# A head's bias in the prompt attention: an operand of the steps that read the scores, in place of a matrix product

## The chip, the cores and the metric

The kernel runs on one core of one Trainium2 chip. The metric is the device time of one launch in microseconds (us). A core has five engines that work side by side, each through its own list of instructions in order, and they wait for one another by semaphores: TensorE (PE; its weight loads are shown as PEld), VectorE (DVE), ScalarE (ACT), GpSimd (POOL) and SyncE (SP), which issues transfers. TensorE writes to PSUM, eight banks of 512 fp32 columns by 128 partitions; the other engines read PSUM and work in SBUF.

## What is computed

One inference step of a one-layer decoder: normalisation with conditioning, a projection, two kinds of attention (stick-breaking attention and gated linear attention), an output projection, an MLP and a last norm, for a prompt of 1024 tokens and eight samples of eight new tokens. The change lies in the stick-breaking attention over the prompt, eight heads of 64:

```python
z = einsum("bqhd,bkhd->bhqk", q, k) * (64 ** -0.5) + bias[None, :, None, None]
causal = k_pos[None, :] < q_pos[:, None]
log_stay = where(causal, log_sigmoid(-z), 0.0)
log_after = cumsum(log_stay, axis=3, reverse=True) - log_stay
w = where(causal, exp(log_sigmoid(z) + log_after), 0.0)
out = einsum("bhqk,bkhd->bqhd", w, v)
```

`bias` is one number for each head. The softplus of z, which is -log_stay, is computed as max(z, 0) + ln(1 + exp(-|z|)).

## The kernel before

The program is a sequence of stages. `stage_prompt_attention` (L1106 on) is the stage of the change; its engine lists are written out by hand, with no planner: each engine's function loops over steps s, and the order of the calls in it is the order on that engine.

Heads go in four pairs. The queries of a pair are cut into two blocks of 512 (c = 1, then 0), the keys into tiles of 128 (j, from the last to the first). `BLOCKS` lists the twelve units of a pair: for c = 1 the key tiles 7 to 0, for c = 0 the tiles 3 to 0. A unit is one key tile against one block of queries, for both heads. Queries that lie wholly before the key tile are left out, so the units at the diagonal are 128, 256, 384 and 512 columns wide and the others 512. Units of up to 256 columns are worked on with both heads in one instruction (`halves`), wider ones with one instruction a head. Scores lie with keys on the partitions and queries along the columns, in three pairs of PSUM banks used in turn (`Z`, NZ = 3); SBUF buffers also come in threes.

For unit u the work is:
- TensorE, `score` (L1198): the product of keys and scaled queries for each head (L1207; an fp32 product is recorded as two instructions a head), then for each head a product of a row tile holding the bias (high and low part, `ops.bias`) with ones (L1210), and at the diagonal a product that adds the causal mask (L1216). The last of them raises `s_z`.
- ScalarE, `chain` (L1275): Abs out of PSUM (L1280), Exp (L1283) and Ln (L1286) in SBUF.
- VectorE, `softplus` (L1310): max(z, 0) plus the logarithm (L1315), a copy rounded to fp32r, `sh` (L1320), and what the rounding left, `sl` (L1322).
- TensorE, `subtract_later` (L1219): subtracts from the scores the sum over later keys, out of `sh` (L1225), `sl` (L1226) and the carry of earlier units (L1231); and `carry` (L1235), four products (L1242, L1244) that add the unit to the running sums in bank 6.
- ScalarE, `carry_hi` (L1294): the running sums rounded (L1299); VectorE, `carry_lo` (L1324): what the rounding left (L1330).
- ScalarE, `weights` (L1288): Exp out of PSUM (L1292); TensorE, `multiply` (L1248): weights times values (L1258) into bank 7.

In step s TensorE's order is subtract and carry of unit s - 2, score of unit s, multiply of unit s - 3. ScalarE's is weights and carry of unit s - 2, then the chain of unit s. VectorE's is softplus of unit s - 1 for the first head, the carry of unit s - 2, softplus of unit s - 1 for the second head; after the last unit of a block it also copies the output (L1337, L1339). Before its loop VectorE splits the biases into high and low part and writes them into the row tile (`bias_rows`, L654 to L663). The queries and keys of a pair are loaded while the pair before it is worked on and scaled by GpSimd (L635).

Of the kernel before, what the change touches and what calls it, by code (L numbers as in the profile page):

```python
# [16 lines left out]
ALU = mybir.AluOpType  # L17
ACT = mybir.ActivationFunctionType

P = 128  # L20
# [567 lines left out]
class PairOperands:  # L588
# [5 lines left out]
    def __init__(self, g, ctx):  # L594
        sb = lambda *a: g.sb(*a, ctx=ctx)
        self.g = g
        self.ones = sb("pa_ones", [P, 512], F32R)
        self.tri = sb("pa_negtri", [P, P], F32R)
        self.pick = sb("pa_pick", [P, 2, P], F32R)
        self.spread = sb("pa_spread", [P, 2, P], F32R)  # L600
        self.b = sb("pa_bias", [P, HEADS])
        self.b_hi = sb("pa_bias_hi", [P, HEADS], F32R)
        self.made = sb("pa_tri_made", [P, P])
        self.loaded = [g.sem(f"pa_qk{i}_loaded") for i in range(2)]
        self.scaled = g.sem("pa_q_scaled")
        self.s_v = g.sem("pa_v_loaded")
        self.s_b = g.sem("pa_bias_loaded")
        self.s_bz = g.sem("pa_bias_zeroed")
        self.s_bd = g.sem("pa_bias_rows_done")
        self.s_c = g.sem("pa_constants")  # L610

    def streamed(self, ctx):
        g = self.g
        sb = lambda *a: g.sb(*a, ctx=ctx)
        self.q = [sb(f"pa_q{i}", [P, TP]) for i in range(2)]
        self.k = [sb(f"pa_k{i}", [P, TP]) for i in range(2)]
        self.later = [sb(f"pa_later{i}", [P, 512], F32R) for i in range(2)]
        self.v = sb("pa_v", [P, NT, SB])
        self.bias = sb("pa_bias_rows", [P, HEADS, P], F32R)

    def load_bias(self, sp):
# [32 lines left out]
    def bias_rows(self, dve):  # L654
        dve.wait_ge(self.s_b, 16)
        dve.tensor_copy(self.b_hi[:], self.b[:]).then_inc(self.s_bd, 1)
        dve.wait_ge(self.s_bd, 1)
        dve.tensor_tensor(self.b[:], self.b[:], self.b_hi[:].bitcast(F32), ALU.subtract).then_inc(self.s_bd, 1)
        dve.wait_ge(self.s_bd, 2)
        dve.wait_ge(self.s_bz, 1)  # L660
        for r, src in ((0, self.b_hi[:].bitcast(F32)), (32, self.b[:]), (64, self.b_hi[:].bitcast(F32)), (96, self.b[:])):
            row = src[r:r + 1].rearrange("p (h o) -> p h o", o=1).to_broadcast([1, HEADS, P])
            dve.tensor_copy(self.bias[r:r + 1], row).then_inc(self.s_bd, 1)  # L663
# [442 lines left out]
def stage_prompt_attention(g, ops):  # L1106
# [25 lines left out]
    def halves(u):  # L1132
        return [slice(0, 2)] if width(u) <= 256 else [slice(0, 1), slice(1, 2)]

    def first(u):
        return u % NB in (0, 8)

# [9 lines left out]
    with ExitStack() as ctx:  # L1147
# [32 lines left out]
        with g.nc.Block() as block:  # L1180
# [16 lines left out]
            def _(pe):  # L1197
                def score(u):  # L1198
                    p, c, j = block_of(u)
                    n, x = width(u), left(c, j)  # L1200
                    keys, cols = slice(j * P, (j + 1) * P), slice(c * 512 + x, (c + 1) * 512)
                    diagonal = j >= c * QB
                    if u % NB == 0:
                        pe.wait_ge(ops.scaled, p + 1)
                    at_least(pe, s_w, 2 * (u - NZ) + 2)
                    for h in range(2):
                        pe.matmul(g.bank[2 * (u % NZ) + h][:, 0:n], ops.k[p % 2][HALF[h], keys], ops.q[p % 2][HALF[h], cols],  # L1207
                                  start=True, stop=False)
                    for h in range(2):
                        done = pe.matmul(g.bank[2 * (u % NZ) + h][:, 0:n], ops.bias[HALF[h], 2 * p + h, :], ops.ones[HALF[h], 0:n],  # L1210
                                         start=False, stop=not diagonal)
                        if not diagonal:
                            done.then_inc(s_z, 1)
                    if diagonal:
                        for h in range(2):
                            pe.matmul(g.bank[2 * (u % NZ) + h][:, 0:P], g.ident16[:], g.causal16[:], start=False,  # L1216
                                      stop=True).then_inc(s_z, 1)
# [54 lines left out]

            @block.scalar
            def _(act):
                def chain(u):  # L1275
                    for h in halves(u):
                        n = 2 * u + h.stop
                        at_least(act, s_sl, n - 2 * NA)
                        act.wait_ge(s_z, n)
                        act.activation(ring(a_, NA, u, h), z(u, h), ACT.Abs).then_inc(s_abs, h.stop - h.start)  # L1280
                    for h in halves(u):
                        act.wait_ge(s_abs, 2 * u + h.stop)
                        act.activation(ring(a_, NA, u, h), ring(a_, NA, u, h), ACT.Exp, scale=-1.0).then_inc(s_exp, h.stop - h.start)  # L1283
                    for h in halves(u):
                        act.wait_ge(s_exp, 2 * u + h.stop)
                        act.activation(ring(a_, NA, u, h), ring(a_, NA, u, h), ACT.Ln, bias=1.0).then_inc(s_ln, h.stop - h.start)  # L1286

                def weights(u):  # L1288
                    at_least(act, s_pv, multiplied(u - NW))
                    for h in halves(u):  # L1290
                        act.wait_ge(s_y, 2 * u + h.stop)
                        act.activation(ring(w, NW, u, h), z(u, h), ACT.Exp).then_inc(s_w, h.stop - h.start)  # L1292

                def carry_hi(u):  # L1294
                    if last(u):
                        return
                    m, x = carries_before(u), left(*block_of(u)[1:])
                    act.wait_ge(s_cs, m + 1)
                    act.copy(later[m % 2][:, x:512], C[:, x:512]).then_inc(s_eh, 1)  # L1299

                for s in range(TOTAL + 2):
                    if s >= 2:
                        weights(s - 2)
                        carry_hi(s - 2)
                    if s < TOTAL:
                        chain(s)

            @block.vector
            def _(dve):
                def softplus(u, h):  # L1310
# [1 line left out]
                    inc = h.stop - h.start  # L1312
                    a = ring(a_, NA, u, h)
                    dve.wait_ge(s_ln, n)
                    dve.scalar_tensor_tensor(out=a, in0=z(u, h), scalar=0.0, in1=a, op0=ALU.max, op1=ALU.add).then_inc(s_sp, inc)  # L1315
                    dve.wait_ge(s_sp, n)
                    at_least(dve, s_y, n - 2 * NS)
                    if u >= NS:
                        dve.wait_ge(s_cs, carries_before(u - NS + 1))
                    dve.tensor_copy(ring(sh, NS, u, h), a).then_inc(s_sh, inc)  # L1320
                    dve.wait_ge(s_sh, n)
                    dve.tensor_tensor(ring(sl, NS, u, h), a, ring(sh, NS, u, h), ALU.subtract).then_inc(s_sl, inc)  # L1322
# [16 lines left out]
                    dve.tensor_tensor(g.op_lo[:, p, cols], O, g.op_hi[:, p, cols], ALU.subtract).then_inc(s_ol, 1)  # L1339

                ops.bias_rows(dve)
                samples = g.sample_o[:].rearrange("d p s q -> d p (s q)")
                dve.tensor_copy(g.op_hi[:, 0:4, TP:T], samples).then_inc(s_so, 1)
                dve.wait_ge(s_so, 1)
# [1314 lines left out]
```

## Time and profile before

| | us |
|---|---|
| median of three runs | 1866.23 (1859.31 to 1869.43) |
| the profiled execution, its own time | 1864.85 |
| its span, first to last instruction | 1863.2 |
| TensorE busy in the span | 1682.8 (90%) |
| VectorE busy | 731.7 (39%) |
| ScalarE busy | 605.2 (32%) |
| GpSimd busy | 438.3 (24%) |
| prompt attention, its first scores to the stage's end | 540.59 to 765.00 |

Times in a row of the profile are counted from the start of the span. A row of a timeline has start, length, engine, line, operation, what it writes and reads, the shape and how many instructions were put together; in brackets stands how long the engine was idle before it and which instruction ended that. The granted clock of TensorE is a share of full speed: 1.00 is 2.4 GHz and 0.50 is 1.2 GHz. Instructions of one engine overlap at their ends, so the distance between starts can be smaller than a length.

### The profile page before, as it was taken

Reading aid. Unit: us, or ns where it says so; the run is one execution under the profiler, and the core shown is the slowest. Engines: PE = TensorE matmul, PEld = TensorE weight load, DVE = VectorE, ACT = ScalarE, POOL = GpSimd, SP = SyncE. Lnnn points to the kernel's source line nnn. Section 1 sums busy time; section 2 is a strip of 40 time slices with the busy share of each in tenths; the row PEclk is TensorE's granted clock in tenths of the full one; section 3 lists DMA queues with packets and bytes.
Section 4 is the critical chain, followed back from the end, with each engine's and each line's share of the span. In section 5 each row is a group of like instructions: output and inputs, shape, how many; then the busy total and the mean of one; then the engine's idle time right before and its main releaser. Section 6 shows DMA issues by size and latency. Waiting matters only on the chain. (4 is left out here: it accounts for less than half of the span.)

```text
span 1863.2 us, 27708 instructions
## 1 busy us (share of the span) xinstructions
PE 1682.8 (90%) x10864; PEld 1463.4 (79%) x10864; DVE 731.7 (39%) x1261; ACT 605.2 (32%) x1132; POOL 438.3 (24%) x307
## 2 busy tenths in 40 slices
PE   4699995999978898787659989999999999999997
PEld 2599994777754444255659889999999999999997
DVE  2401001444457777445912553232323232323225
ACT  3511110333237878444424541212111121212123
POOL 1111103122300000200134553332323232323230
PEclk8699997999989999767879999999999999999999
DMA  9122225576420000564062311111111111111102
GB/s 323 46 82 74 93 73 176 185 217 204 147 108 24 23 1 1 195 160 147 29 234 91 113 46 47 44 45 45 45 45 45 45 45 45 45 45 45 46 12 97
DMA packets 116178, 164.54 MB, mean 88 GB/s; under 512 B 6971, under 2 KB 80142, under 8 KB 116087
## 3 DMA queue, kind: packets, MB, share of 16 engines
q1 hardware_dynamic: 110864, 146.49, 24.3%
q0 software_dynamic: 5120, 16.78, 2.8%
q8 instruction: 59, 0.97, 0.2%
q14 instruction: 33, 0.26, 0.0%
q10 hardware_dynamic: 102, 0.03, 0.0%
HBM read 141.98 MB, written 21.30 MB: 88 GB/s over the span
## 5 line engine op out<-in xcount | busy, mean ns | idle before, releaser
L389 PE MATMUL psum<-op_hi,out_hi 128*128 128x384 f32 (+1 forms) x960 | 320.5, 334 | 3.6 <-DVEq L2456 1.9
L391 PE MATMUL psum<-op_hi,out_lo 128*128 128x384 f32 (+1 forms) x960 | 314.1, 327 | 0.0
L390 PE MATMUL psum<-op_lo,out_hi 128*128 128x384 f32 (+1 forms) x960 | 314.0, 327 | 0.0
L389 PE MATMUL psum<-mlp_a_hi,out_hi 128*128 128x384 f32 (+1 forms) x768 | 251.0, 327 | 0.5 <-DVE x1T L2483 0.5
L391 PE MATMUL psum<-mlp_a_hi,out_lo 128*128 128x384 f32 (+1 forms) x768 | 250.8, 327 | 0.0
L390 PE MATMUL psum<-mlp_a_lo,out_hi 128*128 128x384 f32 (+1 forms) x768 | 250.5, 326 | 0.0
L2373 POOL TENSOR_TENSOR out_lo<-out_raw,out_hi 128x2048 fp32r<-128x2048 f32 x31 | 143.1, 4617 | 271.8 <-ACT out_hi L2396 271.8
L2469 DVE TENSOR_TENSOR mlp_sq<-mlp_relu 128x384 f32<-128x384 f32 (+1 forms) x96 | 88.4, 921 | 280.0 <-ACT mlp_relu L2411 280.0
L389 PEld LDWEIGHTS psum<-op_hi,out_hi 128*128 128x128 f32 x960 | 181.3, 189 | 7.9 <-DVEq L2456 2.8
L390 PEld LDWEIGHTS psum<-op_lo,out_hi 128*128 128x128 f32 x960 | 181.4, 189 | 2.5
L391 PEld LDWEIGHTS psum<-op_hi,out_lo 128*128 128x128 f32 x960 | 181.1, 189 | 0.0
L2483 DVE SCALAR_TENSOR_TENSOR x1T<-psum,modT,x1T 128x384 f32<-128x384 f32 (+1 forms) x192 | 108.7, 570 | 161.9 <-PE psum L391 154.8
L2396 ACT CAST out_hi<-out_raw 128x2048 fp32r<-128x2048 f32 x31 | 59.3, 1912 | 295.8 <-PE psum L391 295.8
L389 PEld LDWEIGHTS psum<-mlp_a_hi,out_hi 128*128 128x128 f32 x768 | 144.2, 188 | 0.8 <-POOL out_lo L2373 0.8
L390 PEld LDWEIGHTS psum<-mlp_a_lo,out_hi 128*128 128x128 f32 x768 | 144.2, 188 | 0.0
L391 PEld LDWEIGHTS psum<-mlp_a_hi,out_lo 128*128 128x128 f32 x768 | 144.2, 188 | 0.0
L2380 POOL TENSOR_TENSOR mlp_a_lo<-mlp_sq,mlp_a_hi 128x384 fp32r<-128x384 f32 (+1 forms) x96 | 92.8, 974 | 207.6 <-ACT mlp_a_hi L2403 207.6
L2411 ACT ACTIVATE mlp_relu<-psum 128x384 f32<-128x384 f32 (+1 forms) x96 | 45.6, 475 | 266.1 <-PE psum L391 266.1
L389 PE MATMUL psum<-in_hi,op_hi 128*128 128x256 f32 (+1 forms) x288 | 80.7, 280 | 0.0
L391 PE MATMUL psum<-in_hi,op_lo 128*128 128x256 f32 (+1 forms) x288 | 80.4, 279 | 0.0
L390 PE MATMUL psum<-in_lo,op_hi 128*128 128x256 f32 (+1 forms) x288 | 80.3, 279 | 0.0
L389 PE MATMUL psum<-op_hi,pg_hi 128*128 128x384 f32 (+1 forms) x192 | 75.7, 394 | 0.0
(331 smaller groups left out, 3004.0 us busy)
## 6 DMA issues: line engine op xcount, KB each, us to landing
sa_k<-in_cache_k SPq DMA_DIRECT2D x64, 256.0 KB, 3.1
sa_v<-in_cache_v POOLq DMA_DIRECT2D x64, 256.0 KB, 3.9
out_raw<-in_w_up SPq DMA_DIRECT2D x16, 1024.0 KB, 5.4
out_raw<-in_w_down SPq DMA_DIRECT2D x16, 1024.0 KB, 4.9
out_raw<-in_w_out SPq DMA_DIRECT2D x12, 1024.0 KB, 4.7
ada_w<-in_w_ada SPq DMA_DIRECT2D x22, 512.0 KB, 4.9
ada_w<-in_w_ada SPq DMA_DIRECT2D x4, 2048.0 KB, 15.4
in_raw<-in_w_in SPq DMA_DIRECT2D x8, 1024.0 KB, 5.9
```

Source lines behind the costliest of these rows:

```text
L389: pe.matmul(out, w_hi, x_hi, start=(k == 0), stop=False)
L390: pe.matmul(out, w_hi, x_lo, start=False, stop=False)
L391: return pe.matmul(out, w_lo, x_hi, start=False, stop=(k == nk - 1))
L2373: pool.tensor_tensor(w.lo[s][:], w.raw[s][:], w.hi[s][:], ALU.subtract).then_inc(w.lo_done, 1)
L2380: pool.tensor_tensor(a_lo[:, m, t0:t0 + tw], q[i % 3][:, 0:tw], a_hi[:, m, t0:t0 + tw], ALU.subtract).then_inc(s_al, 1)
L2396: act.copy(w.hi[s][:], w.raw[s][:]).then_inc(w.hi_done, 1)
L2411: act.activation(r[i % 3][:, 0:tw], g.bank[i % NBANK][:, 0:tw], ACT.Relu).then_inc(s_re, 1)
L2469: dve.tensor_tensor(q[i % 3][:, 0:tw], r[i % 3][:, 0:tw], r[i % 3][:, 0:tw], ALU.mult).then_inc(s_sq, 1)
L2483: dve.scalar_tensor_tensor(out=out, in0=b[:, 0:pw], scalar=g.mod(GA2, kc), in1=out, op0=ALU.mult, op1=ALU.add).then_inc(s_dn, 1)
```

## The change

In units over 256 columns (`by_operand`) the product of the bias row with ones is left out, and the scores in PSUM stay without the bias. Instead the steps that read them get the head's bias as an operand, one column of 128 equal numbers: Abs and the weights' Exp on ScalarE add it as their bias. On VectorE softplus takes the maximum with the negative bias in place of 0, so what it writes is the softplus less the bias; rounding becomes a tensor-scalar step that adds the bias and rounds; the remainder becomes a three-operand step that adds the bias and subtracts the rounded value. Narrower units stay as they were. Two small steps on VectorE make the columns of biases and of negative biases at the stage's start, and ScalarE and VectorE wait for them once.

```diff
     def bias_rows(self, dve):
         dve.wait_ge(self.s_b, 16)
         dve.tensor_copy(self.b_hi[:], self.b[:]).then_inc(self.s_bd, 1)
+        dve.tensor_copy(self.b_all[:], self.b[:]).then_inc(self.s_bn, 1)
+        dve.tensor_scalar(self.b_neg[:], self.b[:], -1.0, None, ALU.mult).then_inc(self.s_bn, 1)
...
+    def by_operand(u):
+        return width(u) > 256
+
+    def bias(t, u, h):
+        head = 2 * (u // NB) + h.start
+        return t[:, head:head + 1]
...
                     for h in range(2):
-                        pe.matmul(g.bank[2 * (u % NZ) + h][:, 0:n], ops.k[p % 2][HALF[h], keys], ops.q[p % 2][HALF[h], cols],
-                                  start=True, stop=False)
-                    for h in range(2):
+                        done = pe.matmul(g.bank[2 * (u % NZ) + h][:, 0:n], ops.k[p % 2][HALF[h], keys], ops.q[p % 2][HALF[h], cols],
+                                         start=True, stop=(by_operand(u) and not diagonal))
+                        if by_operand(u) and not diagonal:
+                            done.then_inc(s_z, 1)
+                    for h in range(2) if not by_operand(u) else ():
                         done = pe.matmul(g.bank[2 * (u % NZ) + h][:, 0:n], ops.bias[HALF[h], 2 * p + h, :], ops.ones[HALF[h], 0:n],
                                          start=False, stop=not diagonal)
...
+                act.wait_ge(ops.s_bn, 2)
...
-                        act.activation(ring(a_, NA, u, h), z(u, h), ACT.Abs).then_inc(s_abs, h.stop - h.start)
+                        b = bias(ops.b_all, u, h) if by_operand(u) else 0.0
+                        act.activation(ring(a_, NA, u, h), z(u, h), ACT.Abs, bias=b).then_inc(s_abs, h.stop - h.start)
...
-                        act.activation(ring(w, NW, u, h), z(u, h), ACT.Exp).then_inc(s_w, h.stop - h.start)
+                        b = bias(ops.b_all, u, h) if by_operand(u) else 0.0
+                        act.activation(ring(w, NW, u, h), z(u, h), ACT.Exp, bias=b).then_inc(s_w, h.stop - h.start)
...
-                    dve.scalar_tensor_tensor(out=a, in0=z(u, h), scalar=0.0, in1=a, op0=ALU.max, op1=ALU.add).then_inc(s_sp, inc)
+                    floor = bias(ops.b_neg, u, h) if by_operand(u) else 0.0
+                    dve.scalar_tensor_tensor(out=a, in0=z(u, h), scalar=floor, in1=a, op0=ALU.max, op1=ALU.add).then_inc(s_sp, inc)
...
+                    if by_operand(u):
+                        b = bias(ops.b_all, u, h)
+                        dve.tensor_scalar(ring(sh, NS, u, h), a, b, None, ALU.add).then_inc(s_sh, inc)
+                        dve.wait_ge(s_sh, n)
+                        dve.scalar_tensor_tensor(out=ring(sl, NS, u, h), in0=a, scalar=b, in1=ring(sh, NS, u, h), op0=ALU.add,
+                                                 op1=ALU.subtract).then_inc(s_sl, inc)
+                        return
                     dve.tensor_copy(ring(sh, NS, u, h), a).then_inc(s_sh, inc)
                     dve.wait_ge(s_sh, n)
                     dve.tensor_tensor(ring(sl, NS, u, h), a, ring(sh, NS, u, h), ALU.subtract).then_inc(s_sl, inc)
...
                 ops.bias_rows(dve)
+                dve.wait_ge(ops.s_bn, 2)
```

## Rows read from the trace of the kernel before

**Rows 1.** The page's busy line: busy us, share of the span, instructions.
```profile
PE 1682.8 (90%) x10864; PEld 1463.4 (79%) x10864; DVE 731.7 (39%) x1261; ACT 605.2 (32%) x1132; POOL 438.3 (24%) x307
```

**Rows 2.** Sums by window, prompt attention: engines PE, PEld, DVE, ACT, POOL; clock; DMA.
```profile
540.59:765.00 224.41, 195.13 (x976) 105.39 (x976) 165.50 (x296) 172.48 (x360) 3.15 (x3) 0.97 0.06 22
```

**Rows 3.** Waits from 560 to 760: us in total, times, longest.
```profile
PEld psum L1225 <- DVE pa_sl L1322: 41.8, 46, 1.9
...
ACT pa_a L1280 <- PE psum L1210: 10.3, 15, 0.8
```

**Rows 4.** Timeline, units 39 to 41: start, us, engine, line, operation, shape, count.
```profile
722.69 0.50 PE L1225 MATMUL psum<-pa_sh,pa_negtri 128*128 128x512 f32 x1 [0.76 <-DVE pa_sl L1322]
...
724.14 0.40 PE L1244 MATMUL psum<-pa_sl,pa_pick 128*128 128x512 f32 x1
...
724.46 1.13 PE L1207 MATMUL psum<-pa_q,pa_k 64*128 64x512 f32 x4
...
725.02 0.80 PE L1210 MATMUL psum<-pa_ones,pa_bias_rows 64*128 64x512 f32 x2
...
725.91 1.09 ACT L1280 ACTIVATE pa_a<-psum 128x512 f32<-128x512 f32 x2 [0.71 <-PE psum L1210]
...
728.98 1.08 ACT L1292 ACTIVATE pa_w<-psum 128x512 f32<-128x512 f32 x2
...
729.93 0.60 ACT L1299 CAST pa_later<-psum 128x512 fp32r<-128x512 f32 x1
...
730.56 0.69 DVE L1330 TENSOR_TENSOR pa_later<-psum,pa_later 64x512 fp32r<-64x512 f32 x1
...
731.29 0.69 DVE L1315 SCALAR_TENSOR_TENSOR pa_a<-psum,pa_a 128x512 f32<-128x512 f32 x1
...
732.01 0.43 DVE L1320 CAST pa_sh<-pa_a 128x512 fp32r<-128x512 f32 x1
...
732.48 0.69 DVE L1322 TENSOR_TENSOR pa_sl<-pa_a,pa_sh 128x512 fp32r<-128x512 f32 x1
...
733.22 0.50 PE L1225 MATMUL psum<-pa_sh,pa_negtri 128*128 128x512 f32 x1 [0.26 <-DVE pa_sl L1322]
```

**Rows 5.** The same timeline, first softplus of unit 39.
```profile
718.25 0.69 DVE L1315 SCALAR_TENSOR_TENSOR pa_a<-psum,pa_a 128x512 f32<-128x512 f32 x1 [0.54 <-ACT pa_a L1286]
```

**Rows 6.** Groups by shape: line, engine, operation, count | busy us, mean ns | idle before.
```profile
L1584 ACT ACTIVATE gl_nx<-psum,gl_negb 128x384 f32<-128x384 f32 x4 | 2.3, 582 | 9.5 <-PE psum L1846 9.5
...
L1280 ACT ACTIVATE pa_a<-psum 128x384 f32<-128x384 f32 x16 | 7.0, 490 | 6.8 <-PE psum L1216 6.8
...
L1789 DVE SCALAR_TENSOR_TENSOR gl_fin<-psum,vecT,gl_silu 128x512 f32<-128x512 f32 x8 | 6.0, 751 | 0.3
...
L1320 DVE CAST pa_sh<-pa_a 128x384 fp32r<-128x384 f32 x16 | 5.8, 360 | 0.6
...
L306 DVE TENSOR_SCALAR n_x<-n_x,n_ss 128x1024 f32<-128x1024 f32 x8 | 6.0, 752 | 13.2 <-ACT n_ss L278 13.2
```

**Rows 7.** Timeline of ScalarE, first norm: two neighbours with scale and bias operands.
```profile
57.48 0.86 ACT L286 ACTIVATE n_tmp<-psum,modT,mul 128x512 f32<-128x512 f32 x1
58.14 0.87 ACT L286 ACTIVATE op_hi<-psum,modT,mul 128x512 fp32r<-128x512 f32 x1
```

**Rows 8.** Timeline of VectorE: the stage's first softplus.
```profile
543.47 0.42 DVE L1315 SCALAR_TENSOR_TENSOR pa_a<-psum,pa_a 128x256 f32<-128x256 f32 x1 [4.08 <-ACT pa_a L1286]
```

**Rows 9.** Sums by window, 598 to 602; the granted clock follows POOL's column.
```profile
598.00:602.00 4.00, 4.00 (x19) 1.94 (x17) 0.42 (x1) 2.44 (x4) 0.00 (x0) 0.57 0.02 6
```

**Rows 10.** Timeline of TensorE: first scores of pairs 2, 3, 4; a wait.
```profile
593.63 0.49 PE L1207 MATMUL psum<-pa_q,pa_k 64*128 64x128 f32 x4
...
597.34 0.50 PE L1225 MATMUL psum<-pa_sh,pa_negtri 128*128 128x512 f32 x1 [1.52 <-DVE pa_sl L1322]
...
648.80 0.38 PE L1207 MATMUL psum<-pa_q,pa_k 64*128 64x128 f32 x2
...
702.74 0.49 PE L1207 MATMUL psum<-pa_q,pa_k 64*128 64x128 f32 x4
```

More of the change, by code:

```diff
@@ L608, in __init__ @@
         self.s_bz = g.sem("pa_bias_zeroed")
+        self.s_bn = g.sem("pa_bias_copies_done")
         self.s_bd = g.sem("pa_bias_rows_done")
@@ L618, in streamed @@
         self.v = sb("pa_v", [P, NT, SB])
+        self.b_all = sb("pa_bias_all", [P, HEADS])
+        self.b_neg = sb("pa_bias_negative", [P, HEADS])
         self.bias = sb("pa_bias_rows", [P, HEADS, P], F32R)
```

## The prediction

> **What bounds the kernel now.** I read five views in this order: the page's busy line, the sums over the stage, its waits, its timeline, and the groups of instructions kept apart by shape. The busy line shows TensorE busy for 90% of the span [rows 1]; that is an average, and most of it is projections and the MLP, which the change does not touch. The stage of the prompt attention runs from 540.59 to 765.00: 224.41 us, with TensorE busy 195.13, ScalarE 172.48, VectorE 165.50 and nearly no DMA [rows 2]. No engine is full there, so a loop of waits sets the pace. In the waits TensorE stands for VectorE's `pa_sl`, and ScalarE's Abs for the product with the bias [rows 3]: each engine waits for another in turn.
>
> Call one key tile of one pair of heads a unit: four pairs of twelve units, eight of them 384 or 512 columns wide ("wide"); units are counted from 0 to 47 through the stage. The timeline shows which loop closes [rows 4]. From the subtraction of unit 39's second head at 722.69, TensorE finishes the sums, starts the scores of unit 41 at 724.46, the bias product ends at 725.82, ScalarE's Abs starts at 725.91, and ScalarE then works without a gap through Exp, Ln, the weights (728.98) and the carry (729.93). VectorE takes the carry's remainder (730.56), then softplus, rounding and remainder of the second head (731.29, 732.01, 732.48), and at 733.22 TensorE subtracts for unit 41. That is 10.53 for two units, 5.27 a unit: the **two-unit loop**. Beside it lies a **one-unit loop** with no bias product in it: carry on ScalarE (0.60), then on VectorE 0.69 + 0.69 + 0.43 + 0.69, TensorE from 722.69 to the end of its sums at 724.54 (1.85), and handovers of some 0.28 in all: 5.23. It has only 0.04 to spare, so what is taken from the first loop alone can come back at most by that much a unit.
>
> Where a pair of heads passes the narrow units, a third path leads into the first full unit and another such into the last: bias product, two Abs, Exp, Ln, then on VectorE both heads' three steps with the carry between them (from 718.25), up to 722.69 [rows 4, 5].
>
> **The change part by part.** *Bias product, removed in the wide units.* 32 of 48 units, two products each. The two run side by side in two halves of the array. Their worth on the path is the shift of the end: the score product ends at 724.46 + 1.13 = 725.59, the bias product at 725.82, so 0.23 [rows 4]. Bounds: 0, where another loop holds, and 0.23; I take 0.23 where the bias lies on the path.
>
> *Operand instead of a constant on ScalarE.* Abs and the weights' Exp of a wide unit now read a column of biases. No wide unit's row shows that; nearest are the gate's Identity with such an operand, 582 ns at 384 columns, against Abs without one at 490 [rows 6]: 0.09 each. It is time lost to the next instruction, too: with two operands, starts lie 0.665 apart (57.48 to 58.14) [rows 7], while two weights without one span 1.08 at 0.60 each, the length of the carry beside them [rows 4], so 0.48 apart; the difference is 0.185 for two. Bounds 0 and 0.09; I take 0.093.
>
> *Operand on VectorE.* Softplus, rounding and remainder all get one. A three-operand step with such a column took 751 ns at 512 columns [rows 6] against 0.69 in the stage [rows 4]: 0.06. The rounding changes from a cast (0.43 at 512, 360 ns at 384, so 0.53 ns a column) to a tensor-scalar step writing rounded floats, which the trace does not show. The nearest is the tensor-scalar step of the first norm with a column: 752 ns for 1024 [rows 6], where the cast's slope would give 0.70. So it keeps the cast's pace and pays 0.05 for the operand: 0.49. The ends are 0.43 and 0.75 (one column at a time, as softplus in rows 4, plus 0.06); I take 0.49, as L306 is the same form but for its output. Three steps: 0.174 a head. The remainder changes from a two- to a three-operand step; both take 0.69 [rows 4], so only the operand counts.
>
> The Trainium skill (VectorE: DVE Perf Modes, "The perf-mode tier table") gives tensor-scalar and copy one line, the double rate for fp32 in SBUF, and names no price for a column operand. By that the rounding would cost what the cast does and VectorE's three prices would be nothing, which is the upper end of the first rival below. The rows speak against the missing price, since 751 stands beside 692.
>
> *Two copies of the biases and their waits.* Two steps of 128x8 on VectorE ahead of the bias rows, some 0.2 to 1 us. VectorE's first softplus starts at 543.47 after 4.08 of idle time [rows 8]; that hides them. Without that cover they would cost up to 1 us once. ScalarE's wait for them comes before its first Abs, which waits for the scores anyway. No DMA is issued or moved.
>
> *The narrow units* keep product, cast and constants.
>
> **The sum, per pair of heads.** The path visits four wide places:
> - into the first full unit: -0.23 for the product, +2 x 0.093 for two Abs ahead of Ln, +2 x 0.174 for two heads on VectorE: +0.30;
> - two turns of the two-unit loop: each -0.23, +4 x 0.093 (two Abs, two weights), +0.174 (one head): +0.32, so +0.64. The loop is then 10.85, 5.42 a unit; the one-unit loop comes to 5.23 + 0.174 = 5.40, just under it;
> - the last unit, as the first: +0.30.
>
> Together +1.24 a pair. The 384-wide units lie off this path: VectorE idles 0.54 before the first full unit's softplus [rows 5], and their two heads add 0.35. Without that cover they would add up to 0.35 twice a pair, 2.8 in all. Four pairs: +5.0. The profiled execution's own time is 1864.85 with a span of 1863.2, so 1.65 lies around it and stays; 1864.85 + 5.0 = 1869.9. The median of the runs, 1866.23, lies 1.4 higher and would give 1871.2. I take 1870.5.
>
> **Rivals.**
> *The operands cost little in place.* If the handovers hide them all, only the product's 0.23 is left at four places a pair: -0.92, -3.7 in all, of which the one-unit loop gives back only part in the middle. If ScalarE's price is paid and VectorE's is not, the first and last places come to -0.23 + 0.186 = -0.04 each and the two turns to -0.23 + 0.372 = +0.14 each: +0.2 a pair, +0.8 in all. So 1861 to 1865.7, middle 1863.5. For it: ScalarE waits for the scores [rows 3]. Against it: in a loop that closes without idle time, every 0.06 counts.
>
> *Rounding falls to one column a step* (the other side: slower). Then it costs 0.75, 0.26 more than I took. The one-unit loop decides, from the point at which rounding takes over 0.51: 5.23 + 0.174 + 0.26 = 5.66, so 0.40 a unit over 5.27, four units, 1.6 a pair; the first and last places 0.30 + 0.52 each, 1.6; and the 384-wide units outgrow their 0.54 by some 0.3 twice, 0.6. 3.8 x 4 = 15, 1880. Against it stands L306.
>
> *TensorE's clock falls more often.* At 598 to 602 the granted clock was 0.57 of full in the mean [rows 9], that is, mostly at 1.2 GHz, after TensorE had idled 1.52 before the product at 597.34 [rows 10], around a narrow unit. The second pair, which begins there, took 55.17 from its first scores to those of the third (593.63 to 648.80), the third 53.94 [rows 10]: 1.23 for a drop. The change takes work from TensorE and lengthens its waits. One drop in each of eight such places instead of one in all would add 7 x 1.23 = 8.6 to the 5.0: 1878.5. Against it: the later pairs pass the same places at full clock. The Trainium skill (TensorE: Matmul & The Clock Gate, "What's actually happening") says that the throttled state is the default and that activity releases it; that speaks against taking work from TensorE. By that rule alone the dearer case would hold.
>
> A gain over 0.5% has no mechanism: 32 x 0.23 = 7.4 is all that TensorE loses.
>
> **How the numbers follow.** Forecast 0.56, cheap operands 0.20, slower clock 0.16, slow rounding 0.08. 0.5% is 9.3 us, about what a measurement of this kernel can tell from no change: under 1857 or over 1875.5. Slower: all of slow rounding (0.08), half of the clock's case (0.08), 0.03 of the forecast by scatter: 0.19. Faster 0.03, by scatter alone. Same 0.78. The range goes from the cheap operands' lower end, 1861, to slow rounding's 1880, and takes in the clock's case at 1878.5; the runs before, 1859.31 to 1869.43, lie as far apart as one of these steps.
>
> **What would show it.** Abs at 512 columns near 0.69 and the weights too, 4 x 0.093 more a unit; softplus and remainder near 0.75; the tensor-scalar step near 0.49, and not 0.43 or 0.75; no product with bias rows in wide units, but 32 left in the narrow ones; the wide stretch at 5.4 to 5.45 a unit; the stage near 229.4; the same clock as before but for single drops. The prediction is wrong if the wide units come closer than 5.25 or further than 5.6, or if the time between the stages changes.

## The result, and the profile after

The changed kernel takes 1870.40 us in the median of 13 runs (1867.11 to 1874.74), the kernel before 1863.24 (1856.13 to 1869.43, 13 runs beside them). The ratio is 1.0040 with a 95% interval of 1.0026 to 1.0053: 4.8 to 9.9 us slower, 7.2 between the medians. The forecast was 1870.5, its shift +5.0 on the profiled execution. The profiled execution after has 1868.28 of its own and a span of 1866.7 (before 1864.85 and 1863.2).

The sums over the stage after, from the first scores to where the row of before ends [rows 2]:

```profile
538.67:768.58 229.91, 190.65 (x912) 99.95 (x912) 176.71 (x296) 184.60 (x360) 3.13 (x3) 0.97 0.06 22
```

The stage went from 224.41 to 229.91, +5.5. TensorE has 64 matmuls less in it and loses 4.5 of busy time, ScalarE gains 12.1 and VectorE 11.2, at the same mean clock. Groups by shape in the stage (count | busy us, mean ns | idle before) give the prices, the last two rows what is left of the product:

```profile
L1345 DVE SCALAR_TENSOR_TENSOR pa_sl<-pa_a,pa_bias_all,pa_sh 128x512 fp32r<-128x512 f32 x48 | 36.1, 751 | 1.7
L1336 DVE SCALAR_TENSOR_TENSOR pa_a<-psum,pa_bias_negative,pa_a 128x512 f32<-128x512 f32 x48 | 36.0, 751 | 10.2 <-ACT pa_a L1305 8.6
...
L1312 ACT ACTIVATE pa_w<-psum,pa_bias_all 128x512 f32<-128x512 f32 x48 | 31.3, 687 | 14.1 <-PE psum L1247 13.9
L1299 ACT ACTIVATE pa_a<-psum,pa_bias_all 128x512 f32<-128x512 f32 x48 | 30.4, 685 | 12.8 <-PE psum L1221 7.1 <-PE psum L1232 5.7
L1343 DVE TENSOR_SCALAR pa_sh<-pa_a,pa_bias_all 128x512 fp32r<-128x512 f32 x48 | 23.4, 487 | 1.7
...
L1299 ACT ACTIVATE pa_a<-psum 128x512 f32<-128x512 f32 x8 | 4.8, 597 | 2.8 <-PE psum L1232 2.8
...
L1226 PE MATMUL psum<-pa_ones,pa_bias_rows 64*128 64x256 f32 x16 | 4.1, 502 | 0.0
...
L1226 PE MATMUL psum<-pa_ones,pa_bias_rows 64*128 64x128 f32 x16 | 2.7, 321 | 0.0
```

Abs takes 685 ns with the operand and 597 without (the eight of the narrow units, both heads in one), the weights 687 and 590 in the same way. Softplus and remainder take 751, the rounding 487: the forecast of [rows 6], 751 and 0.49, to the digit. The waits from 560 to 760 after, which answer to [rows 3]:

```profile
PEld psum L1241 <- DVE pa_sl L1345: 42.5, 36, 1.7
...
ACT pa_a L1299 <- PE psum L1221: 7.1, 15, 0.6
```

ScalarE stands 3 us less for TensorE (the scores end sooner and ScalarE comes to them later; this row does not part the two); TensorE stands for VectorE's remainder longer a time (1.18 in 36 waits, where it was 0.91 in 46). The timeline of the same turn as in [rows 4]:

```profile
724.65 0.50 PE L1241 MATMUL psum<-pa_sh,pa_negtri 128*128 128x512 f32 x1 [0.96 <-DVE pa_sl L1345]
...
726.43 1.13 PE L1221 MATMUL psum<-pa_q,pa_k 64*128 64x512 f32 x4
...
726.75 0.60 ACT L1319 CAST pa_later<-psum 128x512 fp32r<-128x512 f32 x1
...
727.65 1.27 ACT L1299 ACTIVATE pa_a<-psum,pa_bias_all 128x512 f32<-128x512 f32 x2 [0.31 <-PE psum L1221]
...
730.89 1.26 ACT L1312 ACTIVATE pa_w<-psum,pa_bias_all 128x512 f32<-128x512 f32 x2
...
732.15 0.58 ACT L1319 CAST pa_later<-psum 128x512 fp32r<-128x512 f32 x1
...
732.77 0.69 DVE L1358 TENSOR_TENSOR pa_later<-psum,pa_later 64x512 fp32r<-64x512 f32 x1 [0.21 <-ACT pa_later L1319]
...
735.62 0.51 PE L1241 MATMUL psum<-pa_sh,pa_negtri 128*128 128x512 f32 x1 [0.55 <-DVE pa_sl L1345]
```

The turn from unit 39 to unit 41 takes 735.62 - 724.65 = 10.97 (10.53 before). Read the two carries on ScalarE: 726.75 and 732.15 lie 5.40 apart, and VectorE now waits 0.21 for the second one. This is the one-unit loop at the 5.40 that was worked out for it, and it closes here, beside the two-unit loop. The first softplus of unit 39 answers to [rows 5] and that of the stage to [rows 8]:

```profile
719.10 0.62 DVE L1345 SCALAR_TENSOR_TENSOR pa_sl<-pa_a,pa_bias_all,pa_sh 128x384 fp32r<-128x384 f32 x1
...
719.85 0.75 DVE L1336 SCALAR_TENSOR_TENSOR pa_a<-psum,pa_bias_negative,pa_a 128x512 f32<-128x512 f32 x1
```
```profile
541.57 0.42 DVE L1336 SCALAR_TENSOR_TENSOR pa_a<-psum,pa_a 128x256 f32<-128x256 f32 x1 [3.98 <-ACT pa_a L1305]
```

The second still has 3.98 of idle time ahead of it, so the copies of the biases are hidden, as forecast. The first has no bracket any more, but VectorE still idles ahead of it: unit 38's remainder ends at 719.10 + 0.62 = 719.72, so 0.13 of the 0.54 of [rows 5] are left, too little for the view to print. Of the rest 0.36 went into the operands of the 384-wide unit 38, as forecast.

### The profile page after: what moved, and what is told of

Read it like the earlier page. It is cut to its first block and busy times, and to the rows that moved or that the text cites. A ratio compares the mean times of both kernels' runs of the same rounds, so it can differ in the third digit from the quotient of the medians.

```text
span 1866.7 us, 27582 instructions
## 1 busy us (share of the span) xinstructions
PE 1678.2 (90%) x10800; PEld 1459.1 (78%) x10800; DVE 742.3 (40%) x1263; ACT 616.2 (33%) x1132; POOL 438.0 (23%) x307
## 5 line engine op out<-in xcount | busy, mean ns | idle before, releaser
L1241 PEld LDWEIGHTS psum<-pa_sh,pa_negtri 128*128 128x128 f32 x96 | 18.6, 194 | 77.7 <-DVE pa_sl L1345 47.4
```

Source lines behind the costliest of these rows:

```text
L1241: pe.matmul(out[:, 0:n], ops.tri[:], sh[:, u % NS, h, 0:n], start=False, stop=False, skip_group_check=True)
```

## Experiments

In what follows a step is the distance between the subtractions of second heads of neighbouring units, and a turn that of two units. Each kernel's numbers come from a pair of heads in which the granted clock stayed at 1.00 over the steps shown; for before that is the fourth pair of a second profile of it:

```profile
711.50 0.33 PE L1225 MATMUL psum<-pa_sh,pa_negtri 128*128 128x256 f32 x1
...
716.28 0.44 PE L1225 MATMUL psum<-pa_sh,pa_negtri 128*128 128x384 f32 x1 [1.19 <-DVE pa_sl L1322]
...
721.20 0.50 PE L1225 MATMUL psum<-pa_sh,pa_negtri 128*128 128x512 f32 x1 [0.79 <-DVE pa_sl L1322]
...
731.71 0.50 PE L1225 MATMUL psum<-pa_sh,pa_negtri 128*128 128x512 f32 x1 [0.23 <-DVE pa_sl L1322]
...
742.26 0.50 PE L1225 MATMUL psum<-pa_sh,pa_negtri 128*128 128x512 f32 x1 [0.79 <-DVE pa_sl L1322]
```

These are units 37 (256 wide), 38 (384), 39, 41 and 43. All kernels are read in this way, some at the same places of another pair; "pair" is the distance of first scores of two pairs, and each ratio is against runs of the kernel before beside it:

| kernel | step 37 to 38 | step 38 to 39 | turn 39 to 41 | turn 41 to 43 | pair | ratio, 95% |
|---|---|---|---|---|---|---|
| before | 4.78 | 4.92 | 10.51 | 10.56 | 53.9 | 1 |
| product out | 4.77 | 4.70 | 10.40 | 10.40 | 53.2 | 1.0011 [0.9997, 1.0026]; 1.0006 [0.9989, 1.0023] |
| ScalarE's operands, product kept | 4.77 | 5.10 | 10.90 | 10.95 | 55.0 | 1.0054 [1.0037, 1.0071] |
| VectorE's operands, product kept | 5.13 | 4.93 | 10.88 | 10.89 | 55.3 | 1.0046 [1.0029, 1.0062] |
| product out, ScalarE's operands | 4.77 | 4.87 | 10.66 | 10.70 | 54.1 | 1.0006 [0.9992, 1.0020] |
| product out, VectorE's operands | 5.13 | 4.70 | 10.88 | 10.78 | 54.75 | 1.0026 [1.0009, 1.0043] |
| changed kernel (all three) | 5.14 | 4.87 | 10.97 | 10.89 | 55.3 | 1.0040 [1.0026, 1.0053] |
| before, product early in all units | 4.25 | 5.26 | 10.34 | 10.41 | 54.2 | 1.0038 [1.0020, 1.0057] |
| before, product early in wide units | 4.78 | 4.92 | 10.35 | 10.41 | 53.4 | 0.9989 [0.9976, 1.0002] |

**1. The product alone taken out** (the bias is then missing in the wide units; the two copies of the biases at the stage's start, which VectorE's 3.98 of idle time hides, are still made in this kernel).

```diff
-                    for h in range(2):
+                    for h in range(2) if not by_operand(u) else ():
                         done = pe.matmul(g.bank[2 * (u % NZ) + h][:, 0:n], ops.bias[HALF[h], 2 * p + h, :], ops.ones[HALF[h], 0:n],
...
```

> The kernel before with the bias product left out in the wide units and nothing in its place (the bias is missing there): the worth of the product alone. Theory of the two loops: the turn of two units can fall from 10.53 only to 10.46, twice the one-unit loop of 5.23, which holds no product; -0.23 remains at the first and the last wide unit; so -0.6 for a pair of heads (third pair: 53.94 to 53.3) and -2.4 us in all. Rival, the product lies on the path everywhere: 10.30 for the turn, -0.92 a pair, -3.7 in all. Rival, the clock: the time follows single drops of the granted clock and no pair without a drop changes by more than 0.2.

Step 38 to 39 fell by the full 0.22, the turn only by 0.11 to 0.16, to 10.40. Second-head subtractions of units 38, 39, 41 and 43 in a third profile of this kernel:

```profile
717.43 0.44 PE L1241 MATMUL psum<-pa_sh,pa_negtri 128*128 128x384 f32 x1 [1.19 <-DVE pa_sl L1348]
...
722.13 0.50 PE L1241 MATMUL psum<-pa_sh,pa_negtri 128*128 128x512 f32 x1 [0.78 <-DVE pa_sl L1348]
...
732.53 0.50 PE L1241 MATMUL psum<-pa_sh,pa_negtri 128*128 128x512 f32 x1 [0.35 <-DVE pa_sl L1348]
...
742.93 0.50 PE L1241 MATMUL psum<-pa_sh,pa_negtri 128*128 128x512 f32 x1 [0.71 <-DVE pa_sl L1348]
```

Both turns are 10.40, two times 5.20: with the product out the one-unit loop holds, as [rows 4] said (5.23), and keeps half of the 0.23. The pair is 0.76 shorter, the stage some 2.7 in three profiles, and yet the time is not lower (taken up in experiment 8).

**2. ScalarE's operands alone**: the changed kernel with the product put back, the columns holding zeros and VectorE working with constants.

```diff
-        dve.tensor_copy(self.b_all[:], self.b[:]).then_inc(self.s_bn, 1)
+        dve.tensor_scalar(self.b_all[:], self.b[:], 0.0, None, ALU.mult).then_inc(self.s_bn, 1)
...
-                    floor = bias(ops.b_neg, u, h) if by_operand(u) else 0.0
+                    floor = 0.0
...
-                    if by_operand(u):
+                    if False:
...
```

> The kernel before, product kept, with a column of zeros as the bias of Abs and of the weights' Exp in wide units: ScalarE's price alone, same results. Theory of the two loops: +0.19 at the first and at the last wide unit, +0.37 for each turn of two units (10.53 to 10.90); +1.12 a pair, +4.5 us in all. Rival, handovers hide the operands: under +0.2 a pair. Rival, only one operand in two shows because instructions overlap at their ends: +0.56 a pair.

The turn is 723.54 to 734.44, 10.90; step 38 to 39 is +0.18, and step 37 to 38, where a 384-wide unit ends, is unchanged:

```profile
718.44 0.44 PE L1239 MATMUL psum<-pa_sh,pa_negtri 128*128 128x384 f32 x1 [1.19 <-DVE pa_sl L1348]
...
723.54 0.50 PE L1239 MATMUL psum<-pa_sh,pa_negtri 128*128 128x512 f32 x1 [0.96 <-DVE pa_sl L1348]
...
734.44 0.50 PE L1239 MATMUL psum<-pa_sh,pa_negtri 128*128 128x512 f32 x1 [0.42 <-DVE pa_sl L1348]
```

So four operands a turn cost 0.39 (four times 0.093 is 0.37), two ahead of Ln 0.18: no handover hides them. This rules out the rival of cheap operands on ScalarE's side.

**3. VectorE's operands alone**: the same zero columns, ScalarE with constants, the product kept.

```diff
-                        act.activation(ring(a_, NA, u, h), z(u, h), ACT.Abs, bias=b).then_inc(s_abs, h.stop - h.start)
+                        act.activation(ring(a_, NA, u, h), z(u, h), ACT.Abs).then_inc(s_abs, h.stop - h.start)
...
```

> The kernel before, product kept, with columns of zeros as operands of softplus, rounding and remainder on VectorE in wide units: VectorE's price alone, same results. Theory of the two loops: +0.35 at the first and at the last wide unit (both heads), and the one-unit loop decides between: 5.23 + 0.174 = 5.40 a unit, 10.81 for a turn (+0.28); +1.26 a pair, +5.0 us in all. Rival, the two-unit loop alone: 10.70 for the turn (+0.17), +1.04 a pair, +4.2. Rival, handovers hide it: under +0.2 a pair.

Units 13, 14, 15 and 17, the same places of the second pair:

```profile
607.19 0.33 PE L1239 MATMUL psum<-pa_sh,pa_negtri 128*128 128x256 f32 x1
...
612.32 0.44 PE L1239 MATMUL psum<-pa_sh,pa_negtri 128*128 128x384 f32 x1 [1.38 <-DVE pa_sl L1341]
...
617.25 0.50 PE L1239 MATMUL psum<-pa_sh,pa_negtri 128*128 128x512 f32 x1 [0.78 <-DVE pa_sl L1341]
...
628.13 0.50 PE L1239 MATMUL psum<-pa_sh,pa_negtri 128*128 128x512 f32 x1 [0.30 <-DVE pa_sl L1341]
```

The turn is 10.88, as the one-unit loop has it (10.81) and not the two-unit loop alone (10.70). The 0.35 of two heads shows in the step into the 384-wide unit (5.13 against 4.78), and the step into the first full unit behind it is unchanged; which unit's operands the path pays for there is read below, under the places.

**4. The product kept, but issued early**: two units ahead, between the two heads' subtractions, where [rows 4] has TensorE waiting 0.76.

```diff
                     for h in range(2):
                         out = g.bank[2 * (u % NZ) + h]
+                        if h == 1 and u + 2 < TOTAL:
+                            bias_product(u + 2)
                         pe.wait_ge(s_sl, 2 * u + h + 1)
...
```

> The kernel before with the bias product of a unit moved forward on TensorE, into the wait between the two heads' subtractions two units earlier, ahead of the scores that it is added to; no operands. Theory of the two loops: TensorE waits there for VectorE by 0.26 to 0.76 in wide units, so the product costs nothing there and the gain is that of leaving it out, -0.6 a pair and -2.4 us in all, more where narrow units' products leave the path too. Rival, it delays the second head's subtraction: then the one-unit loop grows by up to 0.23 a unit and a pair gets longer by up to 1.5. Rival, the product never was on the path: no change.

It missed: 1868.95, ratio 1.0038 [1.0020, 1.0057], slower. The wide turns did fall, to 10.34 to 10.41. In a pair at full clock that gain is lost again in the narrow units: the third pair took 54.19 against 53.94. TensorE's timeline at the head of the third pair, a unit 128 columns wide:

```profile
661.46 0.33 PE L1231 MATMUL psum<-pa_sh,pa_negtri 128*128 128x128 f32 x1
661.62 0.28 PE L1232 MATMUL psum<-pa_sl,pa_negtri 128*128 128x128 f32 x1
661.83 0.44 PE L1220 MATMUL psum<-pa_ones,pa_bias_rows 64*128 64x384 f32 x2
662.20 0.33 PE L1231 MATMUL psum<-pa_sh,pa_negtri 128*128 128x128 f32 x1
```

The product (L1220) stands between the two heads' subtractions with no idle time on either side, and puts them 0.74 apart (661.46 to 662.20) where before has 0.28 in such a unit. The heads of a narrow unit come together out of one VectorE instruction, so there is no wait to fill. A step that is placed in a wait has to be placed by the unit's kind.

But 0.25 a pair makes 1.0 in all, and the medians differ by 5.9. In the profiled execution the stage took 230.66 from its first scores to the end of the last weights, where before took 221.21, and much of that stands in the second pair, 60.70 long, with one stretch at half clock (0.50 in the third column from the right):

```profile
600.60:614.30 13.70, 13.70 (x45) 6.60 (x46) 6.69 (x13) 6.03 (x14) 0.00 (x0) 0.50 0.00 1
```

The 11 timed runs have a granted clock of 0.933 in the mean, the 31 runs of before beside them 0.938. By the estimate of experiment 8 (0.7 us for 0.001 of clock) that is some 3 of the 5.9. The rest is not placed, and whether the move brings the falls, no run shows.

**5. Product out and ScalarE's operands** (VectorE with constants, so the bias is missing from softplus, rounding and remainder).

```diff
-                    floor = bias(ops.b_neg, u, h) if by_operand(u) else 0.0
+                    floor = 0.0
...
-                    if by_operand(u):
+                    if False:
...
```

> The changed kernel with ScalarE's two operands alone: the product is left out in the wide units, VectorE works with constants (so the bias is missing from its three operations). Theory (the two-unit loop holds the product and ScalarE's operands, the one-unit loop neither): turn 10.53 - 0.23 + 0.37 = 10.67, first and last wide places -0.04 each, a pair +0.20, the whole +0.8: 1864, ratio 1.0005. Rival (leaving the product out gives only the 0.12 a turn that the run without it showed, with ScalarE's operand at 0.37 a turn on top): turn 10.80, a pair +0.45, the whole +1.8.

```profile
716.96 0.44 PE L1241 MATMUL psum<-pa_sh,pa_negtri 128*128 128x384 f32 x1 [1.19 <-DVE pa_sl L1350]
...
721.83 0.50 PE L1241 MATMUL psum<-pa_sh,pa_negtri 128*128 128x512 f32 x1 [0.95 <-DVE pa_sl L1350]
...
732.49 0.50 PE L1241 MATMUL psum<-pa_sh,pa_negtri 128*128 128x512 f32 x1 [0.40 <-DVE pa_sl L1350]
```

The turn is 10.66 (expected 10.67, rival 10.80), the time 1864.05. Against experiment 2 the product's going is now worth 0.24 a turn, the whole 0.23, because the two-unit loop is the longer one by far. A term's worth depends on what else is in the loop.

**6. Product out and VectorE's operands** (ScalarE with constants, so the bias is missing from Abs and the weights).

```diff
...
-                        act.activation(ring(w, NW, u, h), z(u, h), ACT.Exp, bias=b).then_inc(s_w, h.stop - h.start)
+                        act.activation(ring(w, NW, u, h), z(u, h), ACT.Exp).then_inc(s_w, h.stop - h.start)
```

> The changed kernel with VectorE's three operands alone: the product is left out in the wide units, ScalarE works with constants (so the bias is missing from its abs and its weights). Theory (VectorE's operands stand in the one-unit loop, which has no product in it, so leaving the product out can't pay for them): turn 2 x 5.40 = 10.80, first and last wide places +0.12 each, a pair +0.80, the whole +3.2: 1866, ratio 1.0017. Rival (one loop only, with everything in it): turn 10.53 - 0.23 + 0.24 = 10.54, a pair +0.3, the whole +1.1.

```profile
718.29 0.45 PE L1241 MATMUL psum<-pa_sh,pa_negtri 128*128 128x384 f32 x1 [1.37 <-DVE pa_sl L1343]
...
722.99 0.50 PE L1241 MATMUL psum<-pa_sh,pa_negtri 128*128 128x512 f32 x1 [0.79 <-DVE pa_sl L1343]
...
733.87 0.50 PE L1241 MATMUL psum<-pa_sh,pa_negtri 128*128 128x512 f32 x1 [0.53 <-DVE pa_sl L1343]
...
744.65 0.50 PE L1241 MATMUL psum<-pa_sh,pa_negtri 128*128 128x512 f32 x1 [0.89 <-DVE pa_sl L1343]
```

Turns of 10.88 and 10.78 (expected 10.80, rival 10.54), the pair +0.83 (expected +0.80), 1866.76. Against experiment 3 the product's going is worth nothing in the first turn and 0.11 in the second: VectorE's operands stand in the loop that has no product in it.

**7. Product early, in the wide units alone**: experiment 4 with `early(u)`, true where the unit two places earlier is wider than 256; all of the output is computed.

```diff
+                def early(u):
+                    return u >= 2 and len(halves(u - 2)) == 2
...
+                        if h == 1 and u + 2 < TOTAL and early(u + 2):
+                            bias_product(u + 2)
...
```

> The kernel before, all of it computed, with one thing moved: the bias product of a unit is issued between the two heads' subtractions of the unit two places earlier, but only where that earlier unit's heads come one by one (width 384 or 512); behind units of width 128 and 256, whose heads come together, it stays behind the scores. Theory (in a wide unit TensorE waits there for VectorE, so the product is free; moving it everywhere lost in the narrow units because no wait stands there): turns of two wide units 10.36 to 10.41, as when it was moved everywhere, the steps in the narrow units as in the kernel before, the third pair of heads without a fall of the clock 53.4 to 53.7 (before 53.94, moved everywhere 54.19), and the whole 1 to 2 us faster, 1861 to 1862. Rival (the loss came from the move itself, in the wide units' first and last places too): third pair 53.9 or more, and the time that of the kernel before or above it.

The narrow steps are as before or 0.1 shorter, the turns 10.35 and 10.41, the pair 53.4, without a fall of the clock in the stage. The time is 1861.27 (1858.97 to 1863.45), ratio 0.9989 [0.9976, 1.0002]: against before not settled, the interval just reaches 1. Against the changed kernel it is 9 us lower in the medians (before beside them was at 1862.19 and 1863.24), and the two ranges of runs don't touch.

**8. Further profiles**, one execution each, of unchanged kernels and of the one of experiment 1 (which was also timed a second time, 12 runs).

> The kernel before without the bias product in the wide units (the bias is missing there), a second time: its stage was 2.7 us shorter in its profile, but the time showed no gain, because what comes behind the stage was 2.8 us longer there. If that was chance (a lower granted clock in the stage that follows), this run shows the stage again 2.5 to 3 us shorter, what comes behind it within 1.5 us of the kernel before's 1101.4, and a time 1 to 3 us below before's. If leaving the product out itself lengthens what follows (fewer matmuls, the clock granted later), the stage is shorter and what follows is again 2 to 3 us longer, with more of it at the half clock.

> The kernel before, looked at again, unchanged. The open point: twice the bias product left out made the stage some 2.7 to 3 us shorter in the profile, yet the median time was not lower. Theory A (chance in the TensorE clock, which differs from run to run in this stage and more in the one behind it): this look differs from the first one by 1 to 4 us in what comes behind the stage, the pair of heads without a fall of the clock again 53.9. Theory B (leaving the product out brings falls of the clock into the stage or lengthens what follows): here the stage has no or one fall of 3.4 us and what follows is 1101 to 1102 us as in the first look.

> The kernel before, a third look, unchanged; expected as of the second look: by theory A what follows the stage scatters by 1 to 4 us, by theory B it is 1101 to 1102 us again.

> The changed kernel, looked at again, unchanged: turns of two units 10.88 to 10.97 and a pair of heads without a fall of the clock 55.3, as in its first profile (both theories); by theory A falls of 3.4 us stand at other places than in the first look and what follows the stage is anywhere from 1098 to 1105 us.

> The kernel before without the bias product in the wide units (the bias is missing there), a third look: turns 10.40 to 10.42 and a pair without a fall of the clock 53.2 by both theories. By theory A the falls of the clock in the stage are none to two and what follows is anywhere from 1098 to 1105 us; by theory B there is again a fall of 3.4 us in the middle of the stage, as in both looks before it, and what follows is 1101 us or longer.

From the first scores to the end of the last weights the stage took 221.2, 220.8 and 221.1 in three profiles of before, and 218.5, 218.2 and 218.1 with the product out. What follows it took 1101.4, 1102.1 and 1101.4 there, and 1104.2, 1100.9 and 1102.2 here. The windows behind the stage in the first two profiles with the product out (clock in the third column from the right):

```profile
758.50:1862.70 1104.20, 1020.03 (x6132) 967.80 (x6130) 414.41 (x732) 295.96 (x571) 328.29 (x181) 0.93 0.23 74
```
```profile
758.03:1858.90 1100.87, 1019.00 (x6132) 967.50 (x6130) 414.28 (x732) 295.84 (x572) 328.52 (x181) 0.94 0.23 74
```

The same work takes 3.3 more at a slightly lower mean clock; all profiles of this study lie between 1099.1 and 1104.4. Neither theory holds whole. By theory A before was to scatter by 1 to 4 us behind the stage, and it stayed within 0.7; by theory B the product's removal was to lengthen what follows each time, and the second profile has 1100.9.

A stage 2.7 us shorter should show in the medians, and in neither timing did: 1864.42 against 1863.03, and 1863.09 against 1862.19. So 4.1 and 3.6 are missing. The granted clock, which is on record for every run, accounts for some 2.5 of them. With the product out it is 0.934 in the mean of 12 runs, both times; before beside them has 0.938, in 31 and in 35 runs. From one run to another of the same kernel, 0.001 of clock goes with some 0.7 us (an estimate by a straight line through 171 runs, each kernel's about its own mean), and 0.0035 to 0.0038 of it make 2.4 to 2.6. A clock that is lower in both timings speaks against chance. But it does not follow the removal either: with the product kept, experiment 2 has 0.934 too, and with it out and operands on one engine it is 0.937 and 0.938. What lowers it, and where in the program, no run shows.

The medians of the other kernels, too, lie higher against before than their stages do: 8.6 against 4.4 (four pairs of +1.1) in experiment 2, 1.9 against 0.6 in 5, 7.2 against 5.5 for the change itself. Where the clock is lower (0.934 in experiment 2, 0.935 for the change) it takes its share; up to 2 us stay open.

The second profile of the changed kernel has 1874.06, its stage 230.3 against 226.7 of its first, with the pairs at 55.7 and 58.2. Most of its third pair lies in this window (clock 0.90; it was 1.00 in the first profile):

```profile
648.00:700.00 52.00, 45.85 (x205) 24.49 (x205) 38.27 (x65) 40.79 (x80) 1.05 (x1) 0.90 0.03 12
```

Elsewhere, where the clock stayed, its turns are again 10.95 and 10.90. So one and the same kernel differs by 3.6 us in this stage, and the clock is the one difference that the rows show.

## Why the prediction was right, step by step

*The prices.* All were right: ScalarE's operand 88 to 97 ns (685 against 597 and 687 against 590, the latter in narrow units) for 93, VectorE's 59 (751 against 692) for 60, the rounding 487 for 490. The Trainium skill (ScalarE: Activation LUTs, "What ACT_TABLE_LOAD costs") gives about 93 ns for each column operand of an activation; this trace agrees. By the Trainium skill's table for VectorE (VectorE: DVE Perf Modes, "The perf-mode tier table") the tensor-scalar step keeps the double rate, and 487 for 512 columns and 420 for 384 agree (0.52 ns a column, where softplus, 751 and 614, takes 1.07); the operand, which the table does not price, costs 59 on all three steps all the same.

*The loops.* That two loops lie close together, and that VectorE's operands bring the second to 5.40, is shown by experiments 1, 3, 5 and 6: each turn comes out as the longer of the two loops says, within 0.09.

*The places.* First and last wide places: +0.31 and +0.32 a pair for +0.30. "The 384-wide units lie off this path" held too, though the steps look otherwise: in every kernel with VectorE's operands the step into the 384-wide unit grows by 0.36 and the step into the full unit behind it by nothing from them. Read where the full unit's first softplus starts, in before (second profile) and in experiment 3:

```profile
716.76 0.69 DVE L1315 SCALAR_TENSOR_TENSOR pa_a<-psum,pa_a 128x512 f32<-128x512 f32 x1 [0.54 <-ACT pa_a L1286]
```
```profile
612.45 0.75 DVE L1332 SCALAR_TENSOR_TENSOR pa_a<-psum,pa_bias_negative,pa_a 128x512 f32<-128x512 f32 x1 [0.18 <-ACT pa_a L1302]
```

Counted from the second head of the 256-wide unit (711.50 and 607.19), both start after 5.26, and both wait for ScalarE. The 384-wide unit's 0.36 went into VectorE's idle time, of which 0.18 is left; the 0.35 that the path pays is that of the full unit's own two heads behind this start. In the changed kernel the start comes 0.05 sooner (714.64 to 719.85), which is -0.23 for the product and +0.186 for two Abs.

*The turns.* +0.32 each were forecast; measured are +0.46 and +0.33, so this term was too small, in the first turn above all. With VectorE's operands alone the step behind the first full unit is 5.50, not 5.40, in both turns as long as the product stays, and in the first turn without it (in the changed kernel 5.57 and 5.49). VectorE's rows of experiment 6 show what sets it, in the steps 39 to 40 and 40 to 41:

```profile
723.56 0.75 DVE L1334 SCALAR_TENSOR_TENSOR pa_a<-psum,pa_bias_negative,pa_a 128x512 f32<-128x512 f32 x1 [0.62 <-ACT pa_a L1304]
...
725.64 0.69 DVE L1356 TENSOR_TENSOR pa_later<-psum,pa_later 64x512 fp32r<-64x512 f32 x1
...
731.03 0.69 DVE L1356 TENSOR_TENSOR pa_later<-psum,pa_later 64x512 fp32r<-64x512 f32 x1 [0.32 <-ACT pa_later L1317]
```

In the first of the two VectorE waits 0.62 for ScalarE's Ln of unit 40, and then works through both heads and the carry between them without a wait: this is the third path of the prediction, which had it lead into the first full unit and the last only. It leads into unit 40 as well, with two heads' operands (0.35) on it. In the second VectorE waits 0.32 for the carry, and the one-unit loop holds (5.38). The turns make the pair +1.39 for +1.24, four pairs +5.6 for +5.0, and the stage 229.9 for 229.4.

*The time.* That 1870.5 met 1870.40 was partly luck: the shift was too small by some 2 us (7.2 between the medians), and its base, between the profiled execution and the three runs shown, too high by about as much (all 13 runs of before have 1863.24).

*The rivals.* Cheap operands: ruled out by experiments 2 and 3. Rounding at one column a step: ruled out by 487 ns. The clock: the first profile has one fall inside the stage, as before has; the second has several, worth 3.6. Two profiles don't tell how often that is; the forecast's 0.16 for it can't be called wrong.

*The product* was the smallest of a pair's three terms (0.7 alone, where ScalarE's operands cost 1.1 and VectorE's 1.4), and the least sure: in a turn 0.11 to 0.16 alone, 0.24 beside ScalarE's operands, 0 to 0.11 beside VectorE's. No run has the product beside the operands of both engines, so the 0.23 that the sum took there is not shown by itself.

## What to carry to other kernels

Before taking a step out of a loop of waits, work out the next loops behind it, here two: their distance caps what can be gained, and operands added there are paid in full. A column operand is not free on either engine (88 to 97 ns on ScalarE, 59 on VectorE an instruction), so a small product that runs in a wait of an engine with slack can be the cheaper way to add a bias. Moving that product into the wait gave in the turns what removing it gave; but a wait belongs to one kind of unit, and where it is missing, the moved step is paid.

## What the runs showed of the hardware that was not expected

The half clock does not come at fixed places. The stage begins at half clock in every profile; behind that, in their first profiles six of the nine kernels show one short fall inside the stage, in different pairs of heads, one shows none, one three, and the one of experiment 4 two, with one of 13.7 us; the two profiles of the changed kernel show one and several. A turn that holds a short one is longer by 0.5 to 1.1 us (11.48 and 11.89 in the second profile of the changed kernel, against 10.97). Differences below that are to be read from turns at full clock, not from spans.
